# Expert products as two tiles of 64 columns, expert weights loaded from other places, and a transposed router product

### What does this kernel compute?

```
h_lat = _layernorm(ALPHA * h_lat + gt_m * mix, p['ln1_g'], p['ln1_b'])
moe = _hier_moe(_modulate(h_lat, sh_f, sc_f), p)
h_lat = _layernorm(ALPHA * h_lat + gt_f * moe, p['ln2_g'], p['ln2_b'])
...
def _hier_moe(u, p):
    grp_p = jax.nn.softmax((t @ p['w_router_grp'] + p['b_router_grp']).astype(jnp.float32), axis=-1)
    ...
    exp_logits = (t @ p['w_router_exp'] + p['b_router_exp']).astype(jnp.float32)
    ...
    for e in range(N_EXPERTS):
        h = jax.nn.silu(t @ p['w_exp_gate'][e]) * (t @ p['w_exp_up'][e])
        y = y + combine[:, e:e + 1] * (h @ p['w_exp_down'][e])
```

### What was edited?

1. An expert's product, before issued as four matmuls of 32 stationary columns in four column groups, is issued as two of 64 columns.
2. Two more places of 1 MB (`extra`) hold units 0 and 1 of expert 2, loaded once, when both token tiles of the experts' input are ready. The places of expert 0's units 0 and 1 are then filled first for expert 4. The rows that stood in one of the places get a smaller home (`mod_tail` with 3072, `gate_f`).
3. The loads of expert 1's units stand elsewhere in the SP queue: three move from the issue of unit `conv 1 1` to those of the last tail units, two move from `first_pair` to there.
4. The router's product has the router's weights stationary (36 columns) and the tokens moving (128); the logits are copied out by ScalarE and turned back by two transposes. The product of token tile 0 and one tail unit stand between the two transpositions of the tiles.
5. VectorE prepares the bias rows ahead of the last remainder, finishes the experts' input of tile 0 before it takes up tile 1, and does `h_second_rest(1)` before the ranking.

```diff
-        mod_tail, _ = carve(4096, on=o_S)
+        mod_tail, _ = carve(3072, on=o_S)
+        gate_f, _ = carve(D, on=o_kT + D)
...
+        extra = [carve(UC, W, on=on)[0] for on in (o_S, o_S + 2048)]
...
-                if n == at_unit["conv", 1, 1]:
+                if n in (at_unit["tail", 6, 0], at_unit["tail", 6, 1], at_unit["tail", 7, 0]):
                     sp.wait_ge(S("unit_done"), end_of("ret", 1, 4))
-                    for k in range(3):
+                    expert_unit(0, 1, n - at_unit["tail", 6, 0], 0)
+                if n == at_unit["tail", 7, 0]:
+                    sp.wait_ge(S("merged"), 2)
+                    for k in (4, 5):
                         expert_unit(0, 1, k, 0)
...
+            def second_pair():
+                sp.wait_ge(S("h_ready"), NT)
+                for k in range(2):
+                    extra_unit(k)
+                for odd in range(2):
+                    for k in range(2 * (1 - odd), 6):
+                        sp.wait_ge(S("unit_done"), n_before + 6 * odd + k + 1)
+                        expert_unit(2, odd, k, 0)
+
+            def third_pair():
+                for odd in range(2):
+                    for k in range(6):
+                        if odd or k >= 2:
+                            sp.wait_ge(S("unit_done"), n_before + 12 + 6 * odd + k + 1)
+                        expert_unit(4, odd, k, 0)
...
-                sp.wait_ge(S("merged"), 2)
-                for k in (4, 5, 3):
-                    expert_unit(0, 1, k, 0)
+                expert_unit(0, 1, 3, 0)
...
-            tail_unit(7, 1)
             spread_tail(6)
-            spread_tail(7)
...
-                    mm = pe.matmul(o[:, tt, 0:36], xt2(k, tt), wr[:, k, :], start=(k == 0), stop=(k == KC - 1))
+                    mm = pe.matmul(o[0:36, tt, 0:P], wr[:, k, :], xt2(k, tt), start=(k == 0), stop=(k == KC - 1))
                 mm.then_inc(S("routed"), 1)
+
+            def turn_logits():
+                pe.wait_ge(S("logits_left"), NT)
+                o = buf("router")
+                for tt in range(NT):
+                    mm = pe.transpose(o[:, tt, 2 * P:2 * P + 36], logits_T[0:36, tt, :], ident[0:36, 0:36])
+                mm.then_inc(S("logits_turned"), 1)
...
             turn_h(0)
+            route(0)
+            tail_unit(7, 1)
             turn_h(1)
-            route(0)
             route(1)
+            spread_tail(7)
+            turn_logits()
...
+                        x_ = x_pair[:, UC * j + c, SLOTS * odd:SLOTS * (odd + 1)]
                         for i in range(2):
-                            for q in range(2):
-                                x_ = x_pair[:, UC * j + c, SLOTS * odd + 32 * q:SLOTS * odd + 32 * (q + 1)]
-                                mm = pe.matmul(ps[SLOTS * i + 32 * q:SLOTS * i + 32 * (q + 1), 0, :], x_, weights(odd, 2 * j + i)[:, c, :],
-                                               start=(j == 0 and c == 0), stop=(j == 1 and c == UC - 1))
+                            mm = pe.matmul(ps[SLOTS * i:SLOTS * (i + 1), 0, :], x_, weights(odd, 2 * j + i, order == "second")[:, c, :],
+                                           start=(j == 0 and c == 0), stop=(j == 1 and c == UC - 1))
...
                         for half in range(2):
-                            for q in range(2):
-                                mm = pe.matmul(ps[SLOTS * half + 32 * q:SLOTS * half + 32 * (q + 1), 3, :], hT[:, 2 * j + r, 32 * q:32 * (q + 1)],
-                                               weights(odd, 4 + j)[:, 2 * r + half, :], start=(j == 0 and r == 0), stop=(j == 1 and r == 1))
+                            mm = pe.matmul(ps[SLOTS * half:SLOTS * (half + 1), 3, :], hT[:, 2 * j + r, :], weights(odd, 4 + j)[:, 2 * r + half, :],
+                                           start=(j == 0 and r == 0), stop=(j == 1 and r == 1))
...
-            lo_of("mix", 1, 1)
...
             link(dve.tensor_tensor(by_blocks(bias_h), by_rows(bias_rows), by_rows(gt[:, D:2 * D]), ALU.add))
+
+            lo_of("mix", 1, 1)
...
             ln1_asked(0)
+            expert_input(0)
             add_mixed(1, 1)
-            expert_input(0)
             ln1_asked(1)
             expert_input(1)
...
             h_second_rest(0)
+            h_second_rest(1)
...
-            dve.wait_ge(S("routed"), NT)
-            freed(dve.tensor_tensor(lgt, buf("router")[:, :, 0:36], br.unsqueeze(1).broadcast_to([P, NT, 36]), ALU.add), "router")
+            dve.wait_ge(S("logits_turned"), 1)
+            freed(dve.tensor_tensor(lgt, buf("router")[:, :, 2 * P:2 * P + 36], br.unsqueeze(1).broadcast_to([P, NT, 36]), ALU.add), "router")
...
-            h_second_rest(1)
             dve.wait_ge(S("ranked"), 1)
```

More of the change, by code:

```diff
@@ L510, in build @@
         ye_hi = single_pass("ye_hi", W, on=free0 + 9216)
-        ye_lo = single_pass("ye_lo", W, on=free0 + 10240)
+        ye_lo = single_pass("ye_lo", W, on=free0 + 9728)
         ye, _ = carve(W, on=free0 + 9216)
+        extra = [carve(UC, W, on=on)[0] for on in (o_S, o_S + 2048)]
+        logits_T, _ = carve(NT, P, on=free0 + 3072)
         homes = [carve(UC, W, on=on)[0] for on in (o_kc, o_vc, o_vc + 2048, o_XT, o_v, o_v + 2048)]
@@ L555, in filled_times, with weights @@
             return NE // 2 * (rd - 1) if rd and s_ < RING2 else fills_before[s_] + NE // 2 * rd
-        def weights(odd, k):
+        def weights(odd, k, second=False):
+            if second and not odd and k < 2:
+                return extra[k]
             s_ = expert_slot(odd, k)
@@ L605, in expert_unit, with extra_unit @@
                 sp.dma_start(weights(odd, k).rearrange("p k c -> p (k c)"), moe_src(kind, e + odd, j)).then_inc(full_of(expert_slot(odd, k), rd), 16)
+            def extra_unit(k):
+                sp.dma_start(extra[k].rearrange("p k c -> p (k c)"), moe_src(PARTS[k][0], 2, PARTS[k][1])).then_inc(S("extra_full%d" % k), 16)
             for n in range(n_before):
@@ L677, in stream_round @@
                             expert_unit(0, odd, k, rd)
-                next_pair(2, rd)
-                if rd == 0:
+                if rd:
+                    next_pair(2, rd)
+                    next_pair(4, rd)
+                else:
+                    second_pair()
                     sp.wait_ge(S("h_left"), 4)
@@ L683, in stream_round @@
                         sp.dma_start(v, a[name][0:1].broadcast_to([P, D])).then_inc(S("load_gains"), 16)
-                with sp.Fori(4, NE - 1, 2) as e:
+                    third_pair()
+                with sp.Fori(6, NE - 1, 2) as e:
                     next_pair(e, rd)
@@ L1142, in most_filled, with arrived, gate_up_product @@
                     claim("moe_y%d" % tt)
-            def arrived(e, odd, k, rd):
+            def arrived(e, odd, k, rd, order):
                 s_ = expert_slot(odd, k)
-                pe.wait_ge(full_of(s_, rd), e * 8 + 16 * (filled_times(s_, rd) + 1))
-            def gate_up_product(e, odd, rd):
+                if order == "second" and not odd and k < 2:
+                    pe.wait_ge(S("extra_full%d" % k), 16)
+                else:
+                    missed = s_ in EVEN_SLOTS[:2] and order != "first"
+                    pe.wait_ge(full_of(s_, rd), e * 8 + 16 * (filled_times(s_, rd) + 1 - missed))
+            def gate_up_product(e, odd, rd, order):
                 if not odd:
@@ L1155, in gate_up_product, with down_product @@
                     for k in (2 * j, 2 * j + 1):
-                        arrived(e, odd, k, rd)
+                        arrived(e, odd, k, rd, order)
                     for c in range(UC):
+                        x_ = x_pair[:, UC * j + c, SLOTS * odd:SLOTS * (odd + 1)]
                         for i in range(2):
-                            for q in range(2):
-                                x_ = x_pair[:, UC * j + c, SLOTS * odd + 32 * q:SLOTS * odd + 32 * (q + 1)]
-                                mm = pe.matmul(ps[SLOTS * i + 32 * q:SLOTS * i + 32 * (q + 1), 0, :], x_, weights(odd, 2 * j + i)[:, c, :],
-                                               start=(j == 0 and c == 0), stop=(j == 1 and c == UC - 1))
+                            mm = pe.matmul(ps[SLOTS * i:SLOTS * (i + 1), 0, :], x_, weights(odd, 2 * j + i, order == "second")[:, c, :],
+                                           start=(j == 0 and c == 0), stop=(j == 1 and c == UC - 1))
                             if c == UC - 1:
                                 mm.then_inc(S("unit_done" + suffix(rd)), 1)
-            def down_product(e, odd, rd):
+            def down_product(e, odd, rd, order):
                 for j in range(2):
-                    arrived(e, odd, 4 + j, rd)
+                    arrived(e, odd, 4 + j, rd, order)
                     for r in range(2):
                         for half in range(2):
-                            for q in range(2):
-                                mm = pe.matmul(ps[SLOTS * half + 32 * q:SLOTS * half + 32 * (q + 1), 3, :], hT[:, 2 * j + r, 32 * q:32 * (q + 1)],
```

(29 more changed lines are left out.)

### Where does the old version spend its time?

The page is one execution under the profiler, slowest core; times in us unless marked ns, Lnnn a source line. Parts: engine busy times, 40 slices in busy tenths (PEclk is TensorE's granted clock), DMA queues, the critical chain, the costliest instruction groups (busy, mean ns, idle before and its releaser), DMA issues.

```text
span 1631.6 us, 23343 instructions
## 1 busy us (share of the span) xinstructions
PE 1513.6 (93%) x9550; PEld 1049.5 (64%) x9550; DVE 757.1 (46%) x1293; ACT 574.0 (35%) x777; POOL 372.7 (23%) x101
## 2 busy tenths in 40 slices
PE   5999999999998799999999999798989999999996
PEld 2788888887665544443343333477777778788775
DVE  2678886576443821111121121517214645445993
ACT  2431335544332312211121112253334355455551
POOL 0000000011000000000000000276767565555551
PEclk9899999999999899999999999999989999999998
DMA  8632225344776799999999999475436444433330
GB/s 311 203 131 81 78 89 175 127 133 155 283 267 249 289 386 421 422 422 422 422 422 422 422 422 422 170 253 200 136 129 206 132 151 131 134 125 130 130 116 26
DMA packets 120872, 381.03 MB, mean 234 GB/s; under 512 B 9302, under 2 KB 11134, under 8 KB 96222
## 3 DMA queue, kind: packets, MB, share of 16 engines
q1 hardware_dynamic: 120798, 380.02, 62.2%
HBM read 378.95 MB, written 1.05 MB: 233 GB/s over the span
## 4 chain that ended last, share of the span: by engine, by line
PE 59%; DMA 21%; DVE 12%; ACT 3%; issue 2%; POOL 1%; SPq 1%; DVEq 0%; POOLq 0%; ACTq 0%
DMA arena<-in_w_exp_up 17%; PE ps L753 10%; PE ps L754 10%; PE ps L760 10%; PE ps L1161 7%; PE ps L935 3%; PE ps L934 3%; PE ps L941 3%; PE ps L1173 2%; PE ps L834 2%; DVE arena L2260 1%; ACT w_hi L2456 1%; DVE arena L2262 1%; DVE arena L1415 1%; DMA ring<-in_a_w_in 1%
## 5 line engine op out<-in xcount | busy, mean ns | idle before, releaser
L2380 POOL TENSOR_TENSOR w_lo<-ring,w_hi 128x2048 fp32r<-128x2048 f32 x71 | 333.8, 4725 | 190.0 <-ACT w_hi L2456 190.0
L2456 ACT ACTIVATE w_hi<-ring 128x2048 fp32r<-128x2048 f32 x130 | 246.8, 1911 | 332.9 <-PE ps L760 147.5
L753 PE MATMUL ps<-w_hi,xt_hi 128*128 128x512 f32 x512 | 204.4, 399 | 8.1 <-ACT w_hi L2456 5.7
L754 PE MATMUL ps<-w_hi,xt_lo 128*128 128x512 f32 x480 | 189.2, 394 | 0.0
L1489 DVE TENSOR_TENSOR w_lo<-ring,w_hi 128x2048 fp32r<-128x2048 f32 x59 | 134.8, 2287 | 101.9 <-ACT w_hi L2456 101.6
L753 PE MATMUL ps<-w_hi,yt_hi 128*128 128x512 f32 x352 | 142.0, 403 | 5.5 <-DVE yt_lo L1482 2.7
L2043 DVE TENSOR_SCALAR selT<-ps 128x256 fp32r<-128x256 f32 x32 | 13.6, 425 | 247.5 <-ACT arena L2781 247.5
L760 PE MATMUL ps<-w_lo,xt_hi 128*128 128x512 f32 x512 | 126.9, 390 | 1.1 <-POOL w_lo L2380 1.1
L1161 PE MATMUL ps<-ring,arena 128*32 128x512 f32 x1024 | 115.1, 593 | 11.3 <-DMA ring<-in_w_exp_up 10.3
L1161 PE MATMUL ps<-arena 128*32 128x512 f32 x1024 | 115.1, 593 | 11.1 <-DMA arena<-in_w_exp_up 11.1
L753 PEld LDWEIGHTS ps<-w_hi,xt_hi 128*128 128x128 f32 x512 | 97.5, 190 | 33.9 <-issue 5.7
(11 more groups left out here) (320 smaller groups left out, 2449.9 us busy)
## 6 DMA issues: line engine op xcount, KB each, us to landing
ring<-in_w_in SPq DMA_DIRECT2D x40, 1024.0 KB, 5.1
ring<-in_b_w_in SPq DMA_DIRECT2D x40, 1024.0 KB, 5.1
arena<-in_w_exp_gate SPq DMA_DIRECT2D x32, 1024.0 KB, 23.1
arena<-in_w_exp_up SPq DMA_DIRECT2D x32, 1024.0 KB, 25.0
ring<-in_w_exp_gate SPq DMA_DIRECT2D x32, 1024.0 KB, 23.1
ring<-in_w_exp_up SPq DMA_DIRECT2D x32, 1024.0 KB, 25.0
arena<-in_w_exp_down SPq DMA_DIRECT2D x32, 1024.0 KB, 23.3
ring<-in_w_exp_down SPq DMA_DIRECT2D x32, 1024.0 KB, 23.3
```

The costliest lines, as they stand in the source:

```text
L753: pe.matmul(o[:, tt, :], hi[:, k, x_], w[:, c, :], start=(bias is None and j == 0 and c == 0), stop=False)
L754: pe.matmul(o[:, tt, :], lo[:, k, x_], w[:, c, :], start=False, stop=False)
L2380: pool.tensor_tensor(w_lo2[:, slots_of[n]], ring[:, slots_of[n]], w[:, :, :].bitcast(F32), ALU.subtract).then_inc(S("w_lo_full"), 1)
L2456: act.activation(part_of(n)[1][:, :, :], ring[:, slots_of[n]], ACT.Copy).then_inc(S("w_hi_full"), 1)
```

### How fast was the old version?

| | before |
| --- | --- |
| median of 3 runs | 1633.83 us (1629.45 to 1634.58) |
| the profiled execution, its own time | 1633.41 us |
| its span | 1631.6 us |
| TensorE busy | 1513.6 us (93%) |
| VectorE busy | 757.1 us (46%) |
| ScalarE busy | 574.0 us (35%) |
| HBM read | 378.95 MB |
| granted TensorE clock, mean | 0.98 of full speed |
| gate and up products, issued with 32 columns | 2 groups of 1024 records, 115.1 us busy each |

### What was predicted before the run?

The prediction took the experts' stage as bound by full DMA engines and the stretch before it by latency. Its sum was 1633.8 - 1.5 (extra places) - 3.0 (stretch before the experts), about 1629.3 us, range 1625 to 1634.

### Faster or slower?

Change in run time: -0.43%.

The changed kernel takes 1623.49 us (median of 6 runs, 1622.08 to 1627.57); the kernel before takes 1631.24 us (median of 6). The ratio is 0.9957, 95% interval 0.9939 to 0.9975: about 7 us less, between 4 and 10. The traced execution of the changed kernel took 1627.57 us (span 1625.8), the longest of its six.

What follows compares the result with a forecast made beforehand.

Steps and rivals of the forecast that it cites:

- the change acts in two stages: Experts' stage limited by full DMA engines (422 GB/s); the stretch before the experts limited by latency.
- The bias rows off the path: Before the experts: bias rows move into an idle stretch of VectorE; tile 1's input gains about 1.5 us.
- The router stretch: Latency-bound stretch before the experts: -1.8 us at half clock to -4.4 at full clock, -3 likely.
- 1.5 us for tile 1's input: Before the experts: tile 1's input gains about 1.5 us as the bias rows leave the path.
- 0.6 for the ranking: Before the experts: the ranking loses about 0.6 us of remainder.
- 6.69 less 1.7 or 3.4 less 2 to 3: Router: two products took 6.69 us; only tile 1's remains, 1.7 (full clock) or 3.4 (half), plus 2 to 3 extra.
- The extra places: Experts' weight stream: two units fewer after the restart, -5.0 us; later restart gives back 3.4; net -1.5 us.
- The 64 column tiles: Experts' products: half as many records, two side by side at twice the pace, take the same time; no gain.
- tiles that don't run side by side: Experts' products: an expert takes 23.9 us instead of 14.9, kernel about 1910 us; slower overall was given 0.07.
- The start of the sum: Time of the kernel before, 1633.8 us, from which the forecast gains were subtracted.

### Why was the prediction wrong?

The forecast was 1629.3 us in a range of 1625 to 1634, 4.5 us less than before; measured were 1623.49 us, 7 us less. The direction was right; the reason was not, and the time lies 1.5 us under the range. That the forecast gain came within 2.5 us of the measured one is luck: neither of the two terms that made it up came as forecast, and the one that brought the gain wasn't in the sum.

The main cause of the outcome is one that the prediction's sum had no term for: three 1 MB loads of expert weights, that the kernel before issued at 479.4 to 480.9 us, stood in the DMA queues ahead of the mixer weights. With them there, ScalarE waited 11.1 us for the first mixer unit; with them moved behind the mixer units, 3.5 us (3.0 to 3.8 in the five traces with them moved). The 7.6 us between match three units of 2.48 us. From 492 to 500 us the DMA engines of before were full (busy share 1.03), those of the changed kernel at 0.49. The stretch from the first mixer issue to the end of the mixer products fell from 45.7 and 44.2 us (two traces) to 36.4 to 36.5 (five kernels). Moving these three loads alone made the kernel before 8.8 us faster (ratio 0.9946, 0.9927 to 0.9964); the changed kernel with them, and two more, put back was as fast as before (0.9998, 0.9982 to 1.0014). The prediction said that "the change acts in two stages", the experts and the stretch between mixer and experts, and so looked at no row ahead of 528 us. It knew of the loads' move and gave it no price. The trace of before had the row: ScalarE's wait of 11.1 us, behind expert units of which the first product began only at 582.8 us, about 100 us after their issue. This missing term is the step that failed; the router's term and that of the extra places were mis-sized besides.

The Trainium skill, DMA: Bandwidth & Descriptors, section "Two DMAs through the same engine are not ordered", says that descriptors of one queue of an engine start in order; the landing 7.6 us later behind three units agrees.

Point by point:

- **The bias rows off the path.** Right: in the changed kernel they stand at 514.6 to 519.0 us, ahead of the last mixer product (524.87), and the chain no longer passes through them. What that alone brings no run isolated.
- **The router stretch, -3.0 us (from -1.8 to -4.4).** Too large. From the mixer's end to expert 0 it took 33.4 and 31.8 us before and 31.1 to 31.2 with the new order: 0.7 to 2.3 us. The terms that were named (1.5 us for tile 1's input, 0.6 for the ranking, 6.69 less 1.7 or 3.4 less 2 to 3) add up to 4.1 to 5.1 us at full clock and 2.4 to 3.4 at half, so the lower end of 1.8 is not their sum. The estimate of 1.7 us at full clock for tile 1's product was near (1.94 us at 0.99), but not that only this one remains: tile 0's product, 3.63 us at a granted clock of 0.67 over 530 to 540 us, and the tail unit behind it, 1.42 us, stayed on the chain. Tile 1's input was ready at 539.11 us and waited for TensorE until 540.85. The reference was off as well: the 6.69 us of before were taken as the cost of the product's form, and were largely the clock, 0.51 in that stretch, the 1.2 GHz level for nearly all of it, after TensorE had been busy for 5.37 of the 10 us before. With the three loads moved alone the old form took 3.51 us at clock 1.00, and the whole stretch 29.8 us, less than with the new order. So with the three loads out of the way the old order needs 29.8 us and the new one, in all four of its kernels, 31.1 to 31.2: by the traces it brought nothing there and cost 1.3 us. The new order with the three loads alone moved was not run.
- **The extra places, -1.5 us (5.0 less 3.4).** Both parts are in the trace: two units were loaded at 541 us, and the stream restarted 7.1 us after expert 0's start in place of 3.65. Left out was that the stream runs thin after the later restart. In 570 to 582 us it moved 320 to 399 GB/s in place of 422, a deficit of 2.0 us; without the places it moved 421 to 434 in the stretches that follow its restart. That it had fewer loads in line is the likely cause, and was not tested. Measured: the experts' stretch took 455.0 to 455.4 us with the places and 453.8 to 454.7 without, and with only the places taken out of the changed kernel the ratio to the kernel before was 0.9958 against 0.9957.
- **The 64 column tiles, 0.** Right. Gate and up take 6.87 us either way, down 3.57 and 3.58, and the changed kernel with 32 columns has 0.9960 against 0.9957. The strongest way to the other side, tiles that don't run side by side, did not come about.
- **The start of the sum.** It was 1633.8 us, a median of three runs; more runs of the same kernel gave 1631.2 and 1630.0. That alone carries 2.6 of the 5.8 us by which the time was missed; the missing term, less the two terms that were too good, makes the rest. With 1631.2 as its start the same sum and the same width would have given 1626.7 us and 1622.4 to 1631.4, with the measured time inside, for the wrong reason.

The Trainium skill, TensorEngine Tiling (Array Packing), section "Theoretical Speedup", gives up to twofold for a small dimension up to 64 and up to fourfold up to 32. The trace agrees with the ratio of the two: per useful column both forms cost the same, as the 6.87 us in both show.

In the old order of TensorE the two other moved loads work against the gain. In the kernel before with all five moved, three expert units stood between the last two modulation units, the last of which landed 10.24 us after its issue, and the kernel was 5.0 us faster (2.9 to 7.3), against 8.8 us (5.9 to 11.9) with three. These intervals overlap; the traces show the loss in the stretch to expert 0, 34.4 us against 29.8. In the changed kernel TensorE does the transposing and the router's product of tile 0 ahead of that modulation unit, which hides this wait: its stretch is 31.2 us where the old order with five loads moved takes 34.4. The parts of the change therefore don't add: the new order gains back a part of what the two loads cost.

Open is the stretch behind the experts in the traced execution of the changed kernel: 56.7 us to the second layer's first product with low parts, where all others have 53.5 to 55.5. Fifty filler products take 7.84 us there and 5.63 before, with a granted clock of 0.91 in 1020 to 1060 us. The same kernel without the extra places has 54.5 and with 32 columns 53.9, so it may be that one execution; no run isolated it.

### What carries over to other kernels?

List, for each change to the order of loads, what comes out of the queue next after each load that is moved, and who waits for that; while the DMA engines are full, a load issued long before its use delays what is issued behind it by its transfer time (here three units of 2.48 us, and a wait longer by 7.6). Look for such a wait ahead of the stage that the change seems to be about: the gain of a moved load stands where it was, not where it goes. A part that seems to help inside a larger change should be tried alone, as here three moved loads were worth as much as the whole.

### What did the runs show that was not expected?

- The granted clock fell after the long wait for the mixer weights. In the kernel before, TensorE was busy for 1.72 of the 5 us from 500 to 505, and from 505 to 510 its granted clock was 0.53; in the changed kernel, without the long wait, it was busy throughout the first and had 1.00 in the second.
- The same router product, 32 records of 36 moving columns, took 6.69 us and 3.51 us of the chain in two kernels with the same instructions in it, at clock 0.51 and 1.00. In the first, TensorE had had 5.37 of 10 us of work in 540 to 550 us, in the second 8.48.
- DMA engines can show a share of 1.03 and yet move 350 GB/s where 422 is the rule (576 to 579 us of the changed kernel); in the kernel before they moved 387 GB/s at 1.05 from 500 to 508 us. Why is open. The share of busy time doesn't show this, the bytes do.
- Two traces of the unchanged kernel differ by 2.3 us in where expert 0 begins, 568.99 and 566.68. Differences of single spans under 3 us say little here.
